# A transformer block on eight cores: row scale of x taken from its transposed form, rotation sums on VectorE, scores of tile 1 in banks of their own, attention stage in another order

## The chip, the cores and the metric

The kernel runs on the 8 cores of one Trainium2 chip, and each core works alone on its own 256 tokens (plus 64 of the tokens before them). Every core has a TensorE (PE in the rows), a VectorE (DVE), a ScalarE (ACT), a GpSimd (POOL) and a SyncE (SP), which issues the transfers. Each engine runs its own list of instructions in order and waits on semaphores for the others. The metric is the device time in microseconds of the slowest core; lower is better.

## What is computed

The reference is one layer of a hybrid block, in fp32, over x of 2048 x 1024:

```python
h = rms_norm(x, norm_mix_pre)
z = h @ w_in        # q (8x64), k (2x64), v (2x64), sgu u (512), sgu v (512)
q, k = apply_rope(q), apply_rope(k)
a_out = window_sink_attention(q, k, v, attn_sinks)      # chunk of 64 reads itself and the chunk before
g_in = gelu(z[..., o3:])
s_out = spatial_gating(g_in[..., :512], g_in[..., 512:], sgu_ln_g, sgu_ln_b, sgu_w, sgu_b)
mix = concat([rms_norm(a_out, norm_out_attn), rms_norm(s_out, norm_out_sgu)]) @ w_out
x = x + rms_norm(mix, norm_mix_post)
f = swiglu(rms_norm(x, norm_ffn_pre), w_gate, w_up, w_down)
x = x + rms_norm(f, norm_ffn_post)
```

## The kernel before

**Tiles and weights.** A core has two tiles of 128 tokens (t = 0, 1) and a halo of 64 tokens before them. All weights are streamed in pieces of 128 x 1024 fp32 (512 KB) through a ring of 12 slots. Each piece is split into a high and a low part: ScalarE writes `w_hi` (`split_hi`, L356, or L354 for the output projection), then VectorE writes `w_lo` = raw minus high (`split_lo`, L555, or L551 for the output projection, whose pieces are also multiplied by a gain). Every product is then three matmuls (`three`, L807 to L809): high with high, high with low, low with high. A k step of a projection is six matmuls, three for each tile; a piece serves two k steps.

**Stages on TensorE**, in its written order (from L998): the k and v projection `KVZ` (pieces 0 and 1), the q projection (Q0, four pieces, banks `S34`), the gate input V (V0, four pieces, banks `V56`), the other half U (U0, four pieces, banks `Z01`), the output projection (WO0, eight pieces, banks `MIX`: `S34` for tile 0, `Z01` for tile 1), then gate and up in 11 groups (`gate_up`) and the down projection. Between the k steps stand the small pieces of attention: `turn_k`, `turn_q` (transposes of the rotated k and q), `scores`, `turn_probs` (transposes of the probabilities), `weighted` (probabilities with values), `spatial` (gMLP product), `turn_mix` (transposes of the mixed input). The output projection runs first with the attention half of its input (`out_upper`, pieces WO0 to WO0+3), then with the other (`out_lower`, WO0+4 to WO0+7). `turn_h2` transposes the input of the feed-forward, two k steps before the end of `out_lower`; `gate_up(0, 0)` follows.

**Around it.** The row scale of x (`rstdx`) is made from squares of x in token form, which is loaded for this (`xtok`, `xtok_halo`; ScalarE L363, GpSimd `row_scale`). ScalarE's `values` (L372) scales v with it, and VectorE's `rope_products` (L562, L568) scale and rotate k and q; GpSimd adds the two rotation products (`rotate_k` L282, `rotate_q` L288). VectorE's `keys`, `maxima`, `probs_copy`, `attended`, `mix_A`, `norm_stats`, `normed`, `gate`, `mix_B`, `mix_lo` and ScalarE's `exps`, `squares_A`, `gelu_v`, `mix_hi` serve attention and gating. GpSimd computes three products of 128 x 1024 for later, `xg` for each tile (L322) and `gpg` (L323), and small row scales for all stages. `mix_gained` on VectorE waits for `xg` and `gpg`.

Both tiles' scores lie in `S34`, so `scores(1)` waits until the probabilities of tile 0 have been copied out. The order on each engine is written out by hand as a list of calls (TensorE from L998, ScalarE from L456, VectorE from L718, GpSimd from L307, SyncE from L223), and a semaphore counts in that order: `piece_ready(p)` waits until all pieces up to p have been split.

Of the kernel before, what the change touches and what calls it, by code (L numbers as in the profile page):

```python
# [8 lines left out]
ALU = mybir.AluOpType  # L9
# [48 lines left out]
def build_kernel(nc, weights, xt, x_tok, gains, post_mix, pre_ffn, post_ffn, sinks, ln_g, ln_b, sgu_wt, sgu_bt,  # L58
# [15 lines left out]
    xtok = [at(f"xtok{t}", 116 + 4 * t, [D]) for t in range(TILES)] + [at("xtok_halo", 150, [D])]  # L74
# [21 lines left out]
    probs, probsT = at("probs", 202.5, [NH * P]), at("probsT", 206.5, [NH * P])  # L96
# [20 lines left out]
    mhalf, eps = small("mhalf", 3), small("eps", 3)  # L117
    ssx, msx, rstdx = small("ssx", 3), small("msx", 3), small("rstdx", 3)
# [17 lines left out]
    KVZ = [Z01[:, 0, 0:2 * KVW], Z01[:, 1, 0:2 * KVW], KH[:, 0:2 * KVW]]  # L136
    MIX = [S34, Z01]
# [8 lines left out]
    gains_in, cs_in, consts_in, posts_in = sem("gains_in"), sem("cs_in"), sem("consts_in"), sem("posts_in")  # L146
    xT_in = [sem(f"xT_in{k}") for k in range(KD)]
    xtok_in = [sem(f"xtok_in{t}") for t in range(3)]
# [7 lines left out]
    ssx_done, msx_done, rstdx_ready = sem("ssx_done"), sem("msx_done"), sem("rstdx_ready")  # L156
# [49 lines left out]
    with block:  # L206

        @block.sync
        def _(e):
# [19 lines left out]
            for t in (0, 1, HALO):  # L229
                e.dma_start(xtok[t][:, :], x_tok[t, :, :]).then_inc(xtok_in[t], 16)  # L230
            e.dma_start(cs[:, :, :], rope).then_inc(cs_in, 16)
            for p in range(V0, RING):
                load_piece(p)
            for dst, src in ((sinkb, sinks), (bias, halo_bias), (sgub, sgu_bt), (lng, ln_g), (lnb, ln_b)):
                e.dma_start(dst[:, :], src).then_inc(consts_in, 16)
            e.dma_start(sgu_w[:, :, :], sgu_wt).then_inc(consts_in, 16)
            load_piece(RING)
            load_piece(RING + 1)
            for dst, src in ((postm, post_mix), (gpg, pre_ffn), (postf, post_ffn)):
                e.dma_start(dst[:, :], src).then_inc(posts_in, 16)  # L240
            for p in range(RING + 2, NPIECES):
                load_piece(p)
# [8 lines left out]
        def _(e):  # L251
# [3 lines left out]
            e.memset(eps[:, :], EPS).then_inc(pool_consts, 1)  # L255
            e.wait_ge(zeroed, 1)
            e.affine_select(out=ident[:, :], in_=ident[:, :], compare_op=ALU.not_equal, fill=1.0,
                            base=0, pattern=[[-1, P]], channel_multiplier=1).then_inc(pool_consts, 1)
            e.wait_ge(pool_consts, 3)
# [19 lines left out]
            def rotate_k(t):  # L279
                cols = (slice(AW, AW + P), slice(0, P), slice(P, 2 * P))[t]  # L280
                e.wait_ge(rope_mul, t + 1)
                e.tensor_tensor(krot[t][:, :], ropeA[:, cols], ropeB[:, cols], ALU.add).then_inc(rot_done, 1)  # L282

            def rotate_q(t):

                e.wait_ge(rope_mul, 3 + t + 1)
                qv = "p (kv i d) -> p kv i d"
                e.tensor_tensor(qrot[t][:, :].rearrange("p (i kv d) -> p kv i d", kv=KVH, d=HD),  # L288
                                ropeA[:, 0:AW].rearrange(qv, kv=KVH, d=HD),
                                ropeB[:, 0:AW].rearrange(qv, kv=KVH, d=HD), ALU.add).then_inc(rot_done, 1)  # L290

# [15 lines left out]
            row_scale(ssx[:, :], ssx_done, 3, msx[:, :], msx_done, rstdx[:, :], rstdx_ready)  # L307
            for t in range(3):
                rotate_k(t)
            for t in range(TILES):  # L310
                rotate_q(t)

            e.wait_ge(consts_in, 16 * 6)

            e.wait_ge(rot_done, 3 + TILES)
# [3 lines left out]
            e.wait_ge(posts_in, 16 * 3)  # L319
            for t in range(TILES):  # L320
                e.wait_ge(xtok_in[t], 16)
                e.tensor_tensor(xg[t][:, :], xtok[t][:, :], gpg[:, :], ALU.mult).then_inc(xg_done, 1)  # L322
# [7 lines left out]
            for t in range(TILES):  # L330
                row_scale_halves(t, ssm, ssm_done, em, em_done, msm, rstdm, rstdm_ready)
# [804 lines left out]
```

## Time and profile before

| | before |
|---|---|
| device time, median of 3 runs | 289.71 us (288.2 to 291.98) |
| span of the profiled execution (its slowest core) | 286.5 us |
| spans of the 8 cores | 283.3 to 286.5 us |
| TensorE busy | 271.3 us, 95% |
| VectorE busy | 172.5 us, 60% |
| ScalarE busy | 140.5 us, 49% |
| GpSimd busy | 32.0 us, 11% |
| weights and inputs read | 51.54 MB, 184 GB/s over the span |

The span runs from the first to the last instruction on the slowest core. A row of the timeline gives the start in us, the duration in us (for "x2" that of all of them together), the engine, the line, what is written from what, and in brackets how long the engine had been idle and who released it. TensorE's instructions overlap, so the distance between two starts says more than a duration.

### The profile page before, as it was taken

How to read it: one execution, taken by the hardware profiler on the slowest of the kernel's cores; microseconds unless marked ns; L12 is line 12 of the kernel's file. 1: busy time of each engine (PE TensorE's matmuls, PEld its weight loads, DVE VectorE, ACT ScalarE, POOL GpSimd, SP SyncE). 2: the span in 40 equal slices, each digit the busy share in tenths (PEclk: the TensorE clock that was granted, in tenths of full speed). 3: DMA queues.
4: the chain of work that ended last, by engine and by line, in shares of the span. 5: the costliest groups of instructions: out<-in, count | busy, mean ns of one | idle time of the engine just before them, and what ended most of it. 6: DMA issues, size and time to landing. Idle time of an engine off the chain costs nothing.

```text
span 286.5 us, 3515 instructions; the slowest of 8 cores (283.3 to 286.5 us)
## 1 busy us (share of the span) xinstructions
PE 271.3 (95%) x1370; PEld 225.2 (79%) x1370; DVE 172.5 (60%) x215; ACT 140.5 (49%) x223; POOL 32.0 (11%) x47
## 2 busy tenths in 40 slices
PE   6799979959999999999999999999999999999992
PEld 5788858747888888888888888888888888888881
DVE  0842997988679897654664556456645389430222
ACT  2847565676365649444543553455435196410100
POOL 1001452905022120000000000000000000000101
PEclk9799999977999999999999999999999999999999
DMA  5999999951071844825527437357275756600011
GB/s 151 298 328 339 308 322 329 340 180 68 5 239 56 288 131 169 276 82 230 210 90 288 141 155 292 86 210 240 69 279 165 253 176 206 204 23 0 2 73 73
DMA packets 16720, 52.82 MB, mean 184 GB/s; under 512 B 2368, under 2 KB 3520, under 8 KB 16704
## 3 DMA queue, kind: packets, MB, share of 16 engines
q1 hardware_dynamic: 16560, 52.59, 53.9%
q8 instruction: 11, 0.18, 0.3%
q14 instruction: 5, 0.04, 0.1%
q10 hardware_dynamic: 144, 0.01, 0.0%
HBM read 51.54 MB, written 1.05 MB: 184 GB/s over the span
## 4 chain that ended last, share of the span: by engine, by line
PE 79%; DMA 5%; SPq 4%; DVE 4%; ACT 3%; POOL 2%; issue 2%; DVEq 0%; POOLq 0%; ACTq 0%
PE S L809 11%; PE S L807 11%; PE S L808 11%; PE V L809 8%; PE V L807 8%; PE V L808 8%; PE Z L807 6%; PE Z L809 6%; PE Z L808 6%; DMA w_raw<-weights 5%; POOL qrot L288 2%; SPq L221 1%; ACT probs L386 1%; DVE w_lo L551 1%; DVE ropeB L568 1%
## 5 line engine op out<-in xcount | busy, mean ns | idle before, releaser
L555 DVE TENSOR_TENSOR w_lo<-w_raw,w_hi 128x1024 fp32r<-128x1024 f32 x78 | 93.2, 1235 | 22.9 <-ACT w_hi L356 22.8
L356 ACT ACTIVATE w_hi<-w_raw 128x1024 fp32r<-128x1024 f32 x78 | 78.2, 1052 | 12.4 <-DMA w_raw<-weights 12.4
L807 PE MATMUL V<-w_hi,h2T_hi 128*128 128x512 f32 x96 | 38.0, 396 | 0.0
L809 PE MATMUL V<-w_hi,h2T_lo 128*128 128x512 f32 x96 | 37.5, 390 | 0.0
L808 PE MATMUL V<-w_lo,h2T_hi 128*128 128x512 f32 x96 | 37.4, 390 | 0.0
L807 PE MATMUL S<-w_hi,h2T_hi 128*128 128x512 f32 x80 | 31.6, 395 | 0.0
L809 PE MATMUL S<-w_hi,h2T_lo 128*128 128x512 f32 x80 | 31.2, 390 | 0.0
L808 PE MATMUL S<-w_lo,h2T_hi 128*128 128x512 f32 x80 | 31.2, 390 | 0.0
L809 PEld LDWEIGHTS V<-w_hi,h2T_lo 128*128 128x128 f32 x96 | 18.0, 188 | 3.9
L808 PEld LDWEIGHTS V<-w_lo,h2T_hi 128*128 128x128 f32 x96 | 18.0, 188 | 3.6
L807 PEld LDWEIGHTS V<-w_hi,h2T_hi 128*128 128x128 f32 x96 | 18.0, 188 | 3.6
L443 ACT ACTIVATE sil<-V,rstdy 128x256 f32<-128x256 f32 x12 | 5.6, 475 | 30.4 <-PE V L809 30.4
L700 DVE SCALAR_TENSOR_TENSOR act<-V,rstdy,sil 128x256 f32<-128x256 f32 x12 | 5.7, 483 | 21.6 <-ACT sil L443 21.6
L272 POOL TENSOR_TENSOR ef<-ssf,eps 128x1 f32<-128x1 f32 x2 | 0.4, 190 | 161.9 <-ACT squares L453 161.9
L443 ACT ACTIVATE sil<-S,rstdy 128x256 f32<-128x256 f32 x10 | 4.8, 475 | 27.4 <-PE S L809 27.4
L809 PEld LDWEIGHTS S<-w_hi,h2T_lo 128*128 128x128 f32 x80 | 15.0, 188 | 3.2
L808 PEld LDWEIGHTS S<-w_lo,h2T_hi 128*128 128x128 f32 x80 | 15.0, 188 | 3.0
L807 PEld LDWEIGHTS S<-w_hi,h2T_hi 128*128 128x128 f32 x80 | 15.0, 188 | 3.0
L807 PE MATMUL Z<-w_hi,actT_hi 128*128 128x512 f32 x44 | 17.2, 391 | 0.0
L809 PE MATMUL Z<-w_hi,actT_lo 128*128 128x512 f32 x44 | 17.1, 389 | 0.0
L808 PE MATMUL Z<-w_lo,actT_hi 128*128 128x512 f32 x44 | 17.1, 389 | 0.0
L809 PE MATMUL S<-w_hi,actT_lo 128*128 128x512 f32 x44 | 17.1, 389 | 0.0
(196 smaller groups left out, 495.5 us busy)
## 6 DMA issues: line engine op xcount, KB each, us to landing
w_raw<-weights SPq DMA_DIRECT2D x86, 512.0 KB, 4.6
xT<-xt SPq DMA_DIRECT2D x8, 160.0 KB, 6.2
w_raw<-weights SPq DMA_DIRECT2D x4, 256.0 KB, 6.3
xtok<-x_tok SPq DMA_DIRECT2D x2, 512.0 KB, 13.4
out<-y SPq DMA_DIRECT2D x4, 256.0 KB, 2.1
xtok_halo<-x_tok SPq DMA_DIRECT2D x1, 512.0 KB, 14.7
postm<-post_mix SPq DMA_DIRECT2D x1, 512.0 KB, 10.3
gpg<-pre_ffn SPq DMA_DIRECT2D x1, 512.0 KB, 11.5
```

Of the source, the lines that this page charges most:

```text
L221: e.dma_start(xT[:, k, :], xt[:, k, :]).then_inc(xT_in[k], 16)
L288: e.tensor_tensor(qrot[t][:, :].rearrange("p (i kv d) -> p kv i d", kv=KVH, d=HD), ropeA[:, 0:AW].rearrange(qv, kv=KVH, d=HD), ropeB[:, 0: ...
L356: ins = e.activation(w_hi[s][:, :], w_raw[s][:, :], ACT.Copy)
L386: ins = e.activation(probs[:, chunk(h)], S34[:, h // PAIRS, chunk(h % PAIRS)], ACT.Exp, bias=mneg[t][:, h:h + 1], scale=HD ** -0.5, accum_ ...
L443: e.activation(sil[t][:, :], FF[n % 4][:, 0:GW], ACT.Silu, scale=rstdy[:, t:t + 1]).then_inc(sil_done, 1)
L551: e.scalar_tensor_tensor(out=w_lo[s][:, :], in0=w_raw[s][:, :], scalar=gain[:, c:c + 1], in1=w_hi[s][:, :].bitcast(F32), op0=ALU.mult, op1 ...
L555: e.tensor_tensor(w_lo[s][:, :], w_raw[s][:, :], w_hi[s][:, :].bitcast(F32), ALU.subtract).then_inc(w_split, 1)
L568: ins = e.scalar_tensor_tensor(out=rb[:, :, a, :], in0=zz[:, :, 1 - a, :], scalar=r, in1=c[:, :, 32 + 32 * a:64 + 32 * a].to_broadcast([P, ...
L700: e.scalar_tensor_tensor(out=act[t][:, :], in0=FF[n % 4][:, GW:2 * GW], scalar=rstdy[:, t:t + 1], in1=sil[t][:, :], op0=ALU.mult, op1=ALU. ...
L807: e.matmul(out_ap, lhi, rhi, start=start, stop=False)
L808: e.matmul(out_ap, lhi, rlo, start=False, stop=False)
L809: return e.matmul(out_ap, llo, rhi, start=False, stop=stop)
```

## The change

1. **Row scale.** ScalarE squares x in its transposed form (`square_x`, eight of 128 x 320), GpSimd sums the eight into `xsum` (seven additions of 128 x 320), TensorE sums over the partitions with three matmuls against a column of ones (`sum_x`, after k step 1 of q), VectorE scales and adds epsilon (`mean_x`), GpSimd takes the power. The three ScalarE squares of 128 x 1024 and the load of the halo's tokens are gone.
2. **Rotation sums.** The five additions of `rotate_k` and `rotate_q` move from GpSimd to VectorE, behind the products.
3. **Banks.** Scores, probabilities and their transposes of tile 0 lie in `Z01`, those of tile 1 in `S34`, with a buffer of probabilities for each tile. `scores(1)` waits for no copy; the U projection, which accumulates in `Z01`, waits for both copies of tile 0.
4. **Order.** All engines' lists change. GpSimd's `xg` and `gpg` come after its row scales for attention and gating; the loads of `xtok` and of the gains for them come after WO0+3.

The core of the diff. First the buffers and banks, and SyncE's loads:

```diff
-    xtok = [at(f"xtok{t}", 116 + 4 * t, [D]) for t in range(TILES)] + [at("xtok_halo", 150, [D])]
+    xtok = [at(f"xtok{t}", 116 + 4 * t, [D]) for t in range(TILES)]
...
+    SC = [Z01, S34]
...
-            for t in (0, 1, HALO):
-                e.dma_start(xtok[t][:, :], x_tok[t, :, :]).then_inc(xtok_in[t], 16)
...
+            for p in range(WO0, WO0 + 4):
+                load_piece(p)
+            for t in range(TILES):
                 e.dma_start(xtok[t][:, :], x_tok[t, :, :]).then_inc(xtok_in[t], 16)
```

GpSimd's list:

```diff
-            row_scale(ssx[:, :], ssx_done, 3, msx[:, :], msx_done, rstdx[:, :], rstdx_ready)
-            for t in range(3):
-                rotate_k(t)
-            for t in range(TILES):
-                rotate_q(t)
...
-            e.wait_ge(posts_in, 16 * 3)
-            for t in range(TILES):
-                e.wait_ge(xtok_in[t], 16)
-                e.tensor_tensor(xg[t][:, :], xtok[t][:, :], gpg[:, :], ALU.mult).then_inc(xg_done, 1)
-            e.tensor_tensor(gpg[:, :], postm[:, :], gpg[:, :], ALU.mult).then_inc(gpg_done, 1)
+            for k in range(1, KD):
+                e.wait_ge(sq_done, k + 1)
+                if k > 1:
+                    e.wait_ge(xsum_done, k - 1)
+                e.tensor_tensor(xsum[:, :], (xsum if k > 1 else sq[0])[:, :], sq[k % 4][:, :],
+                                ALU.add).then_inc(xsum_done, 1)
+            e.wait_ge(msx_done, 1)
+            e.tensor_tensor(rstdx[:, :], msx[:, :], mhalf[:, :], ALU.pow).then_inc(rstdx_ready, 1)
...
             scale_B(0)
             scale_B(1)
+            e.wait_ge(posts_in, 16 * 3)
+            for t in range(TILES):
+                e.wait_ge(xtok_in[t], 16)
+                e.tensor_tensor(xg[t][:, :], xtok[t][:, :], gpg[:, :], ALU.mult).then_inc(xg_done, 1)
+            e.wait_ge(xg_done, TILES)
+            e.tensor_tensor(gpg[:, :], postm[:, :], gpg[:, :], ALU.mult).then_inc(gpg_done, 1)
```

VectorE's list:

```diff
-            split_lo(V0)
+            mean_x()
             for t in range(3):
                 rope_k(t)
+            split_lo(V0)
             split_lo(V0 + 1)
+            keys()
+            split_lo(V0 + 2)
             rope_q(0)
-            split_lo(V0 + 2)
-            keys()
             rope_q(1)
             split_lo(V0 + 3)
+            maxima(0)
             split_lo(U0)
+            maxima(1)
             split_lo(U0 + 1)
-            maxima(0)
+            probs_copy(0)
```

TensorE's list, behind the V projection and in the output projection:

```diff
+            turn_probs(0)
             u_banks = [Z01[:, t, :] for t in range(TILES)]
+            e.wait_ge(pTa_done, 1)
+            e.wait_ge(pTv_done, 1)
...
+            spatial(0)
             out_upper(0, range(0, 2))
-            spatial(0)
             spatial(1)
-            out_upper(0, range(2, 3), lambda: turn_mix(0, 1))
-            out_upper(0, range(3, 4))
+            turn_mix(0, 1)
+            out_upper(0, range(2, 4))
```

What the new lists put where, at three places. The first is VectorE around the first piece of V, whose low part is written from slot 6 (`w_lo_79`). Before:

```order
L555 TENSOR_TENSOR w_lo_78<-w_raw_66,w_hi_54 128x1024
L555 TENSOR_TENSOR w_lo_79<-w_raw_67,w_hi_55 128x1024
L562 SCALAR_TENSOR_TENSOR ropeA<-Z,rstdx,cs 128x128
L568 SCALAR_TENSOR_TENSOR ropeB<-Z,rstdx,cs 128x2x32 x2
L562 SCALAR_TENSOR_TENSOR ropeA<-Z,rstdx,cs 128x128
L568 SCALAR_TENSOR_TENSOR ropeB<-Z,rstdx,cs 128x2x32 x2
```

And of the changed kernel, on the same engine at the same place:

```order
L568 TENSOR_TENSOR w_lo_78<-w_raw_66,w_hi_54 128x1024
L588 TENSOR_SCALAR msx<-T 128x3
L575 SCALAR_TENSOR_TENSOR ropeA<-Z,rstdx,cs 128x128
L581 SCALAR_TENSOR_TENSOR ropeB<-Z,rstdx,cs 128x2x32 x2
L598 TENSOR_TENSOR krot_126<-ropeA,ropeB 128x128
L575 SCALAR_TENSOR_TENSOR ropeA<-Z,rstdx,cs 128x128
L581 SCALAR_TENSOR_TENSOR ropeB<-Z,rstdx,cs 128x2x32 x2
L598 TENSOR_TENSOR krot_127<-ropeA,ropeB 128x128
L575 SCALAR_TENSOR_TENSOR ropeA<-KH,rstdx,cs 128x128
L581 SCALAR_TENSOR_TENSOR ropeB<-KH,rstdx,cs 128x2x32 x2
L598 TENSOR_TENSOR krot_128<-ropeA,ropeB 128x128
L568 TENSOR_TENSOR w_lo_79<-w_raw_67,w_hi_55 128x1024
```

The split of the first V piece has moved from ahead of the three rotations of k to behind them, and each rotation has its addition with it.

The second place is VectorE in the output projection, where `w_lo_75` to `w_lo_78` are WO0 to WO0+3 and `mixT_lo_104` (`mixT_lo_105` before) is the low part of tile 1's transposed attention. Of the changed kernel:

```order
L656 TENSOR_SCALAR aO_146<-aO_146,rsA 128x512
L564 SCALAR_TENSOR_TENSOR w_lo_75<-w_raw_63,gain,w_hi_51 128x1024
L564 SCALAR_TENSOR_TENSOR w_lo_76<-w_raw_64,gain,w_hi_52 128x1024
L690 TENSOR_TENSOR mixT_lo_104<-T,mixT_hi_102 128x512
L564 SCALAR_TENSOR_TENSOR w_lo_77<-w_raw_65,gain,w_hi_53 128x1024
L564 SCALAR_TENSOR_TENSOR w_lo_78<-w_raw_66,gain,w_hi_54 128x1024
L564 SCALAR_TENSOR_TENSOR w_lo_79<-w_raw_67,gain,w_hi_55 128x1024
L679 SCALAR_TENSOR_TENSOR sB_113<-V,sgub,gu_111 128x128 x4
```

Before, the same engine had split WO0 to WO0+3 ahead of `norm_stats`, and here it stood at WO0+4 and WO0+5:

```order
L551 SCALAR_TENSOR_TENSOR w_lo_79<-w_raw_67,gain,w_hi_55 128x1024
L631 TENSOR_SCALAR aO_141<-aO_141,rsA 128x512
L551 SCALAR_TENSOR_TENSOR w_lo_80<-w_raw_68,gain,w_hi_56 128x1024
L663 TENSOR_TENSOR mixT_lo_105<-T,mixT_hi_103 128x512
L652 SCALAR_TENSOR_TENSOR sB_114<-V,sgub,gu_112 128x128 x4
```

The splits of WO0+2 and WO0+3 now stand behind `mixT_lo_104`, which on ScalarE and TensorE depends on `turn_mix(0, 1)`; in TensorE's list that stands behind the first two chunks of `out_upper` and the second `spatial`.

The third place is GpSimd's list around the large products. Before:

```order
L316 MEMSET sgu_w 64x4x64
L322 TENSOR_TENSOR xg_116<-xtok_91,gpg 128x1024
L322 TENSOR_TENSOR xg_117<-xtok_92,gpg 128x1024
L323 TENSOR_TENSOR gpg<-postm,gpg 128x1024
L265 TENSOR_TENSOR msA<-ssA,eps 128x1
```

Of the changed kernel:

```order
L275 TENSOR_TENSOR msB<-ssB,eps 128x1
L277 TENSOR_TENSOR rsB<-msB,mhalf 128x1
L327 TENSOR_TENSOR xg_115<-xtok_91,gpg 128x1024
L327 TENSOR_TENSOR xg_116<-xtok_92,gpg 128x1024
L329 TENSOR_TENSOR gpg<-postm,gpg 128x1024
L282 TENSOR_TENSOR em<-ssm,eps 128x1
```

The three products have moved from ahead of the first row scale of attention to behind the last one of the gating branch.

## Rows read from the trace of the kernel before

**Rows 1.** The page, parts 1 and 2: TensorE's busy time; its granted clock.

```profile
PE 271.3 (95%) x1370; PEld 225.2 (79%) x1370; DVE 172.5 (60%) x215; ACT 140.5 (49%) x223; POOL 32.0 (11%) x47
...
PEclk9799999977999999999999999999999999999999
```

**Rows 2.** Waits of TensorE: who waited, for whom, us in total, times, longest.

```profile
PE Z L807 <- DVE hx_lo L536: 2.9, 1, 2.9
PE KH L908 <- DVE aO L631: 1.7, 1, 1.7
PE T L849 <- POOL qrot L288: 1.6, 2, 0.8
...
PE S L875 <- ACT probs L386: 1.3, 2, 0.7
```

**Rows 3.** Windows: stretch, length, busy us by engine, granted clock, DMA share, GB/s.

```profile
9.50:13.50 4.00, 4.00 (x23) 4.00 (x22) 3.58 (x8) 3.13 (x6) 0.00 (x0) 0.57 1.02 321
57.40:69.13 11.73, 8.66 (x57) 6.64 (x57) 10.63 (x21) 8.11 (x23) 2.63 (x5) 0.71 0.33 108
...
95.20:282.00 186.80, 185.80 (x845) 153.49 (x843) 102.40 (x111) 83.04 (x111) 4.60 (x12) 1.00 0.47 166
```

**Rows 4.** Timeline of TensorE: first instructions of the stages.

```profile
19.70 0.50 PE L807 MATMUL S<-w_hi,hx_hi 128*128 128x512 f32 x1 [0.62 <-DVE w_lo L555]
...
30.72 0.39 PE L807 MATMUL V<-w_hi,hx_hi 128*128 128x512 f32 x1
...
39.44 1.10 PE L866 MATMUL S<-kT,qT 64*64 64x128 f32 x32
...
83.15 0.48 PE L807 MATMUL S<-w_hi,mixT_hi 128*128 128x512 f32 x1
...
92.81 1.03 PE L952 MATMUL V<-ident,h2n 128*128 128x128 f32 x8
...
95.06 0.40 PE L807 MATMUL V<-w_hi,h2T_hi 128*128 128x512 f32 x1
```

**Rows 5.** Groups of VectorE by form, 0 to 90 us: count, busy us, mean ns.

```profile
L555 DVE TENSOR_TENSOR w_lo<-w_raw,w_hi 128x1024 fp32r<-128x1024 f32 x16 | 20.1, 1288 | 8.9 <-ACT w_hi L356 8.8
...
L663 DVE TENSOR_TENSOR mixT_lo<-T,mixT_hi 128x512 fp32r<-128x512 f32 x2 | 1.4, 692 | 2.8 <-ACT mixT_hi L417 2.8
```

**Rows 6.** Timeline of VectorE.

```profile
28.53 1.23 DVE L555 TENSOR_TENSOR w_lo<-w_raw,w_hi 128x1024 fp32r<-128x1024 f32 x1 [5.08 <-ACT w_hi L356]
30.05 0.35 DVE L562 SCALAR_TENSOR_TENSOR ropeA<-Z,rstdx,cs 128x128 f32<-128x128 f32 x1 [0.29 <-ACT vA L372]
...
33.62 0.75 DVE L562 SCALAR_TENSOR_TENSOR ropeA<-S,rstdx,cs 128x512 f32<-128x512 f32 x1 [0.42 <-POOL krot L282]
34.29 0.87 DVE L568 SCALAR_TENSOR_TENSOR ropeB<-S,rstdx,cs 128x256 f32<-128x256 f32 x2
...
44.24 1.22 DVE L600 TENSOR_REDUCE mraw<-S 128x8 f32<-128x1024 f32 x1
...
51.01 2.87 DVE L551 SCALAR_TENSOR_TENSOR w_lo<-w_raw,gain,w_hi 128x1024 fp32r<-128x1024 f32 x1 [0.23 <-ACT w_hi L354]
...
82.14 1.28 DVE L551 SCALAR_TENSOR_TENSOR w_lo<-w_raw,gain,w_hi 128x1024 fp32r<-128x1024 f32 x1
...
89.56 1.28 DVE L671 TENSOR_TENSOR mg<-S,gpg 128x512 f32<-128x512 f32 x2
```

**Rows 7.** Timeline of GpSimd.

```profile
27.12 0.87 POOL L267 TENSOR_TENSOR rstdx<-msx,mhalf 128x3 f32<-128x3 f32 x1
30.86 0.46 POOL L282 TENSOR_TENSOR krot<-ropeA,ropeB 128x128 f32<-128x128 f32 x1 [2.87 <-DVE ropeB L568]
...
48.05 4.75 POOL L322 TENSOR_TENSOR xg<-xtok,gpg 128x1024 f32<-128x1024 f32 x2 [6.30 <-DMA postf<-post_ffn]
52.76 3.39 POOL L323 TENSOR_TENSOR gpg<-postm,gpg 128x1024 f32<-128x1024 f32 x1
...
79.63 1.48 POOL L267 TENSOR_TENSOR rsB<-msB,mhalf 128x1 f32<-128x1 f32 x1
```

## What the change was predicted to do

> **What bounds the kernel now.** I read the page first: TensorE is busy 271.3 of 286.5 us [rows 1]. Then the windows: from 95.20 to 282.00 it is busy 185.8 of 186.8 us at full clock [rows 3], so whatever the change does to the moment at which the feed-forward starts goes to the end one for one. That moment, the first matmul of `gate_up(0, 0)`, is 95.06 [rows 4]. The profiled execution spans 286.5 us and the median of the runs is 289.71, 3.2 more. I work out the shift of 95.06 and add it to 289.71.
>
> Up to there TensorE loses time in two ways. Its waits behind the q projection's start are 1.7 (`turn_mix` for `mix_A`), 1.6 (`turn_q` for GpSimd's sums) and 1.3 us (`turn_probs` for the exponentials) [rows 2], 4.6 together. And from 57.40 to 69.13 the mean granted clock is 0.71 [rows 3], part of the stretch at the lower level (1.2 instead of 2.4 GHz): 0.29 x 11.73 = 3.4 us. Each wait costs some 0.2 more than its row shows, since matmuls before and after it no longer overlap; with six of them I put the loss at 9.2 us. That is all a better order could win, and the question is what the new order waits for instead.
>
> **Prices.** 48 matmuls of q take 30.72 - 19.70 = 11.0 us [rows 4]: a k step 1.36, a chunk's three matmuls 0.68. A split on VectorE is 1.22 to 1.28 alone, some 1.14 to 1.2 from start to start [rows 5, 6]. A 512-column low part is 0.69, 0.6 start to start [rows 5]. The two products for q take 33.62 to 35.16, 1.54 [rows 6]. Scores take 1.1 [rows 4]. The new adds of 128 x 320 on GpSimd stand between 0.46 for 128 columns and 4.75 / 2 = 2.37 for 1024 [rows 7]: 0.87 each on a straight line, 6.1 for seven.
>
> **Start of V.** The three ScalarE squares of 1024 columns go and eight of 320 come, fewer columns in all, in gaps where ScalarE waits for loads: nothing, for the first q piece is still late from its load, and half a us if that cover is gone. GpSimd's 6.1 us of adds interleave with VectorE's splits, which ended at 28.53 - 5.08 = 23.45 [rows 6]; I let them end at 25.0 (bounds 23.5 and 26). Then `mean_x` 0.2, the power 0.87 [rows 7], five value copies 1.7 (the gap from the power's end, 27.99, to VectorE's 30.05 bounds them at 2.06) [rows 6, 7]: 27.9. Each rotation was 30.86 - 30.05 = 0.8 up to GpSimd's start [rows 6, 7] and now has its addition behind it; I take 1.0 (bounds 0.9 and 1.3), three are 3.0. Only then comes the split of the first V piece, 1.2: 32.2, where before it was done at 29.76, ahead of TensorE's 30.72. TensorE would be there at 31.2 (0.3 for `sum_x`, bounded by 0 and 0.5, and 0.15 for a slower first split). **Wait 1.0**; it also hides any lateness of `sum_x`.
>
> **V and scores.** From V's start: k step and `turn_k` 1.6, `keys` 0.95, a split 1.14, `rope_q(0)` 1.54 + 0.1 + 0.6 = 2.25 (the addition by the 0.6 of 512 columns), so `turn_q(0)` can run 6.0 behind the start; TensorE reaches it after 4.35. **Wait 1.7**, and 0.45 for `turn_q(1)`: 2.15 against 1.6 before. The addition is cheaper than on GpSimd, but VectorE starts it late. `scores(1)` no longer waits; that is a true gain, which replaces the 1.3 us at `turn_probs(1)` by 0.15.
>
> **U waits for the copies.** U accumulates in the bank of tile 0's scores. From the end of `scores(0)` VectorE does `maxima(0)` 2.4 (its reduction alone is 1.22 [rows 6]), a split 1.14, `maxima(1)` 1.6, a split 1.14, two copies 1.25: 7.5. TensorE has k step, scores, two k steps and `turn_probs`, 5.8. **Wait 1.75**, against none before. `weighted(1)` then waits 0.35 for `mix_A(0)`, which stands ahead of `probs_copy(1)` on VectorE.
>
> **Output projection.** WO0 is split behind `normed` and `mix_A(1)`: **wait 0.95**. WO0+2 is split behind `mix_lo(0, 1)`, and that hangs on `turn_mix(0, 1)`: ScalarE's high part 0.6, the low part 0.6, the split 1.28, latencies 0.1. **Wait 2.55**, which no speed elsewhere hides, since TensorE has nothing between. `turn_mix(1, 0)` waits 0.2.
>
> Sum of the new waits: 1.0 + 2.15 + 0.15 + 1.75 + 0.35 + 0.95 + 2.55 + 0.2 = 9.1, with `sum_x` and the slower first split 9.55, against 9.2. So `out_lower` starts at 83.15 + 0.4 = 83.5: the gains of the reordering are used up by it.
>
> **GpSimd's large products.** Here is the term that decides. They took 2.37 each at 48.05, where VectorE was partly idle. The split at 51.01 took 2.87 instead of 1.28 [rows 6]: it began to work when the second `xg` ended at 52.80, and `gpg` took 3.39 from 52.76 [rows 7], its 2.37 and the 1.0 until that split ended. So a GpSimd product and a VectorE instruction with two inputs in SBUF take turns, one whole instruction each. Now the three products start when the second `rsB` is done: 79.63 + 1.48 = 81.1 before [rows 7], 81.6 here. `mix_B(1)` gets in first (0.4, 82.05). Then in turn: `xg` to 84.4, split WO0+6 to 85.65, `xg` to 88.0, split WO0+7 to 89.2, `gpg` to 91.55, four feed-forward splits to 96.1, `mix_gained` 1.2 (1.28 [rows 6]) to 97.3, `h2` 0.7 and 0.65. TensorE waits 0.75 for WO0+6 and 2.85 for WO0+7, has ten chunks more (6.8) to 96.7, and waits 1.4 for `h2`: `turn_h2` begins at 98.1, not 92.81, and with the second half at 98.75, its 0.4 and the two chunks (1.46) `gate_up` starts at 100.6. **Shift 5.5 us.** Bounds: nothing from the products if they lie in VectorE's gaps, then +0.6; all three in the way twice over, +8.
>
> The Trainium skill (SBUF — State Buffer, section on the two separate sides) says that the port pair shared by VectorE and GpSimd is an exclusive lock for a whole instruction, and gives about 115 ns for a handover. The 2.87 us of rows 6 agree. By its figure three handovers would add an estimated 0.35 us to the shift.
>
> **Clock.** It fell after a wait of 2.9 us (0.57 from 9.50) and in the 4.5 us in which TensorE waited most (0.71) [rows 2, 3]. The waits of 2.55 and 2.85 are of that size. After the first, VectorE and GpSimd set the pace up to 89.2, so a slow TensorE costs nothing. After the second, four to five us at the lower level cost 1.7 to 2.7, of which the 1.4 in front of `h2` covers most: 0.3 to 1.3, I take 0.8.
>
> **Forecast.** 5.5 + 0.8 = 6.3: 289.7 + 6.3 = 296.0 us; its own range 293.5 to 298.5. Chance 0.45.
>
> **Rivals.**
> - *The products don't hold the path*: they run while VectorE waits or works from PSUM. For it: `mix_lo`, `gate` and `mix_gained` read PSUM. Against it: the splits of WO0+6, WO0+7 and four more stand right there. Shift 0.6, no clock loss of weight: 290.3. With waits of V and U somewhat smaller or larger, 288.5 to 292.5. Chance 0.34.
> - *An earlier fall of the clock*: in V or U, after waits of 1.7 and 1.75 us, TensorE paces all others, and 2.7 us of loss stay. Against it: 1.6 us in two waits at 37 to 41 us left the clock at full [rows 1, 2]. 296.0 + 2.7 = 298.7. Chance 0.15.
> - *Faster*: VectorE keeps ahead, so that the waits for the V piece, the q sums, the copies and WO0 vanish and only the 2.55 at WO0+2 is left, and the products hide. Then -9.2 + 0.45 + 2.55 = -6.2: 283.5. It decides once all new waits together are under 3.4 us (9.2 - 5.8). Against it stand four places where VectorE's list puts the needed instruction behind others. Chance 0.06.
>
> **Numbers.** A measurement of this kernel can tell about 2%, 5.8 us, from no change, so the bounds are 283.9 and 295.5. The forecast's case lies above the upper bound for three fifths of its chance (0.27), the clock's wholly (0.15), and 0.04 of the second: 0.46. Faster 0.06; within 2% 0.48. The range leaves out the faster case and the tails of the others: 289 to 299.5.
>
> **What the profile would show.** The first V matmul near 32.2, released by `w_lo`; waits at `turn_q(0)` (1.7) and at U's start for a copy of `probsT` (1.75); at WO0+2 a wait of 2.5 for `w_lo`, with VectorE idle before `mixT_lo`. `xg` from about 82, splits of 3 us and more beside it, and waits of 3 us for WO0+7 and 1 to 2 for `h2n`. `gate_up` at 100 or 101 and from there a busy TensorE. I am wrong if TensorE's wait for WO0+7 is under 1 us, or if the start of U waits for nothing.

## The result and the profile after

The changed kernel takes **297.06 us** in the median of 4 runs (296.25 to 298.21), the kernel before beside it 289.02 (4 runs): ratio 1.0257, 95% interval 1.0221 to 1.0294, a loss of 8.0 us (7.4 against the 289.71 from which the forecast started). The profiled execution spans 294.5 us on its slowest core, 8.0 more than before. In some executions one or both dies were granted a lower clock and took some per cent longer, so every time in this document is from executions without that, except in e9 to e12, where all were so and the kernel before itself took 308.36 us; the rows of e4 are from cores of a mixed execution that kept their clock.

The page of the changed kernel, parts 1 and 2 as in [rows 1]:

```profile
PE 273.9 (93%) x1376; PEld 226.5 (77%) x1376; DVE 179.0 (61%) x221; ACT 139.1 (47%) x225; POOL 30.9 (10%) x49
...
PEclk9999999999797999999999999999999999999999
```

TensorE's waits, as in [rows 2] (who waited, for whom, us in total, times, longest):

```profile
PE S L835 <- DVE w_lo L564: 6.8, 4, 2.6
PE Z L835 <- DVE hx_lo L549: 3.4, 1, 3.4
PE T L883 <- DVE qrot L607: 1.8, 2, 1.5
...
PE Z L835 <- DVE probsT L639: 1.3, 1, 1.3
```

The waits for `mix_A` and for the exponentials are gone; four waits of 6.8 us for split pieces of the output projection stand in their place, and 1.3 us in front of U. The windows, as in [rows 3] (busy us of PE, PEld, DVE, ACT, POOL; granted clock; DMA share; GB/s):

```profile
9.50:13.50 4.00, 4.00 (x20) 4.00 (x21) 3.31 (x7) 3.71 (x9) 0.94 (x1) 1.00 1.05 327
...
76.00:80.00 4.00, 4.00 (x13) 3.12 (x13) 3.36 (x11) 2.58 (x6) 0.73 (x2) 0.67 0.00 0
...
87.00:91.00 4.00, 1.23 (x5) 0.48 (x3) 4.00 (x3) 3.32 (x4) 3.24 (x1) 1.00 0.75 236
91.00:95.00 4.00, 3.48 (x10) 2.80 (x11) 4.00 (x5) 0.69 (x2) 0.44 (x1) 0.66 0.00 1
...
101.00:290.00 189.00, 187.92 (x857) 155.33 (x855) 103.62 (x112) 84.81 (x115) 4.60 (x13) 1.00 0.52 164
```

From 101 us on TensorE is as full as before [rows 3]. From 87 to 91 VectorE is busy all 4.00 us, GpSimd 3.24, TensorE 1.23. TensorE's timeline beside [rows 4]:

```profile
31.56 0.39 PE L835 MATMUL V<-w_hi,hx_hi 128*128 128x512 f32 x1
...
50.80 0.47 PE L835 MATMUL Z<-w_hi,hx_hi 128*128 128x512 f32 x1 [1.29 <-DVE probsT L639]
...
68.00 0.47 PE L835 MATMUL S<-w_hi,mixT_hi 128*128 128x512 f32 x1 [0.93 <-DVE w_lo L564]
...
74.94 0.54 PE L835 MATMUL S<-w_hi,mixT_hi 128*128 128x512 f32 x1 [2.60 <-DVE w_lo L564]
...
85.66 0.48 PE L835 MATMUL S<-w_hi,mixT_hi 128*128 128x512 f32 x1
...
88.20 0.47 PE L835 MATMUL S<-w_hi,mixT_hi 128*128 128x512 f32 x1 [0.91 <-DVE w_lo L564]
91.52 0.47 PE L835 MATMUL S<-w_hi,mixT_hi 128*128 128x512 f32 x1 [2.39 <-DVE w_lo L564]
100.73 1.03 PE L979 MATMUL V<-ident,h2n 128*128 128x128 f32 x8
102.98 0.40 PE L835 MATMUL V<-w_hi,h2T_hi 128*128 128x512 f32 x1
```

`gate_up(0, 0)` starts at 102.98 instead of 95.06: 7.9 of the 8.0 us are lost by then. `out_lower` starts at 85.66 instead of 83.15, so 2.5 are lost before it and 5.4 between it and the feed-forward. Who held VectorE there (its timeline, as in [rows 6], and below it GpSimd's, as in [rows 7]):

```profile
73.00 0.69 DVE L690 TENSOR_TENSOR mixT_lo<-T,mixT_hi 128x512 fp32r<-128x512 f32 x1 [3.94 <-ACT mixT_hi L417]
...
82.10 2.62 DVE L686 TENSOR_SCALAR sB<-sB,rsB 128x512 f32<-128x512 f32 x1 [0.43 <-POOL rsB L277]
84.64 0.68 DVE L690 TENSOR_TENSOR mixT_lo<-KH,mixT_hi 128x512 fp32r<-128x512 f32 x1
85.24 2.81 DVE L564 SCALAR_TENSOR_TENSOR w_lo<-w_raw,gain,w_hi 128x1024 fp32r<-128x1024 f32 x1
...
88.58 2.79 DVE L564 SCALAR_TENSOR_TENSOR w_lo<-w_raw,gain,w_hi 128x1024 fp32r<-128x1024 f32 x1
91.30 4.62 DVE L568 TENSOR_TENSOR w_lo<-w_raw,w_hi 128x1024 fp32r<-128x1024 f32 x4
```

```profile
82.04 4.94 POOL L327 TENSOR_TENSOR xg<-xtok,gpg 128x1024 f32<-128x1024 f32 x2
87.05 3.24 POOL L329 TENSOR_TENSOR gpg<-postm,gpg 128x1024 f32<-128x1024 f32 x1
```

While `xg` and `gpg` run, the three VectorE instructions with all their inputs in SBUF are stretched: `mix_B(1)` from 0.49 to 2.62, the splits of WO0+6 and WO0+7 from 1.28 to 2.8. The low parts, which read one input from PSUM, keep their 0.68, and the four splits behind 91.30 are back at 1.15 from start to start.

**What the slowest core hides.** The kernel before has one late core: its q projection starts at 19.70 on core 5, at 17.0 to 17.8 on the seven others of the execution of [rows 4] (17.11 on core 3). After the change all eight start at 18.5 to 20.0. Core 3 of before, TensorE and VectorE:

```profile
17.11 0.50 PE L807 MATMUL S<-w_hi,hx_hi 128*128 128x512 f32 x1 [1.02 <-DVE w_lo L555]
```

```profile
13.06 1.13 DVE L536 SCALAR_TENSOR_TENSOR hx_lo<-xT,gain,hx_hi 128x320 fp32r<-128x320 f32 x2
15.83 2.36 DVE L555 TENSOR_TENSOR w_lo<-w_raw,w_hi 128x1024 fp32r<-128x1024 f32 x2 [1.64 <-ACT w_hi L356]
```

Core 2 of after, TensorE, VectorE and GpSimd:

```profile
18.54 0.50 PE L835 MATMUL S<-w_hi,hx_hi 128*128 128x512 f32 x1 [0.48 <-DVE w_lo L568]
```

```profile
14.44 2.22 DVE L549 SCALAR_TENSOR_TENSOR hx_lo<-xT,gain,hx_hi 128x320 fp32r<-128x320 f32 x2
17.02 6.23 DVE L568 TENSOR_TENSOR w_lo<-w_raw,w_hi 128x1024 fp32r<-128x1024 f32 x4 [0.36 <-ACT w_hi L356]
```

```profile
14.23 6.81 POOL L308 TENSOR_TENSOR xsum<-xsum,sq 128x320 f32<-128x320 f32 x5 [0.26 <-ACT sq L365]
```

The last two low parts of x take 2.22 instead of 1.13, and the first q piece is split 1.2 us later: ScalarE reaches it behind the new squares, and VectorE takes turns with GpSimd's additions. Medians over the eight cores: V starts at 30.6 instead of 28.7, `out_lower` at 84.8 instead of 81.8, `gate_up` at 101.9 instead of 93.7.

The cores also differ at the other end. From 91 to 95 us the clock falls on five cores of the changed kernel and stays at 1.00 on cores 4, 5 and 6. Core 4, its window and two rows of TensorE:

```profile
91.00:95.00 4.00, 4.00 (x19) 3.29 (x18) 4.00 (x5) 1.31 (x5) 0.44 (x1) 1.00 0.02 4
```

```profile
98.27 1.03 PE L979 MATMUL V<-ident,h2n 128*128 128x128 f32 x8
...
100.52 0.39 PE L835 MATMUL V<-w_hi,h2T_hi 128*128 128x512 f32 x1
```

From the start of `out_lower` to `gate_up` these three cores take 15.7 us and the five others 17.3 to 17.5, against 11.9 on all cores before. So of the 5.4 us lost there on the slowest core, 3.75 come without any fall of the clock, and the fall adds some 1.65.

### The profile page after: what moved, and what is told of

Same layout as the page of the kernel before. It is cut to its first block, busy times and chain, and to the rows that moved or that the text cites. A ratio compares the mean times of both kernels' runs of the same rounds, so it can differ in the third digit from the quotient of the medians.

```text
span 294.5 us, 3545 instructions; the slowest of 8 cores (292.0 to 294.5 us)
## 1 busy us (share of the span) xinstructions
PE 273.9 (93%) x1376; PEld 226.5 (77%) x1376; DVE 179.0 (61%) x221; ACT 139.1 (47%) x225; POOL 30.9 (10%) x49
## 4 chain that ended last, share of the span: by engine, by line
PE 80%; DVE 12%; DMA 2%; issue 2%; ACT 1%; POOL 1%; DVEq 0%; POOLq 0%; ACTq 0%
PE S L835 12%; PE S L836 12%; PE S L837 12%; PE V L837 8%; PE V L835 8%; PE V L836 8%; PE Z L835 6%; PE Z L836 5%; PE Z L837 5%; DVE w_lo L564 3%; DMA gain<-gains 2%; DVE w_lo L568 1%; DVE sB L686 1%; PE KH L1010 1%; DVE mixT_lo L690 1%
## 5 line engine op out<-in xcount | busy, mean ns | idle before, releaser
L568 DVE TENSOR_TENSOR w_lo<-w_raw,w_hi 128x1024 fp32r<-128x1024 f32 x78 | 93.7, 1242 | 14.2 <-ACT w_hi L356 14.2
L836 PEld LDWEIGHTS V<-w_lo,h2T_hi 128*128 128x128 f32 x96 | 18.1, 188 | 3.6
## 6 DMA issues: line engine op xcount, KB each, us to landing
gpg<-pre_ffn SPq DMA_DIRECT2D x1, 512.0 KB, 15.4
postf<-post_ffn SPq DMA_DIRECT2D x1, 512.0 KB, 17.7
```

The costliest lines, as they stand in the source:

```text
L568: e.tensor_tensor(w_lo[s][:, :], w_raw[s][:, :], w_hi[s][:, :].bitcast(F32), ALU.subtract).then_inc(w_split, 1)
L836: e.matmul(out_ap, lhi, rlo, start=False, stop=False)
```

## The experiments

Two theories were on trial. *Turns*: a GpSimd product and a VectorE instruction with its inputs in SBUF alternate, one whole instruction each, and TensorE pays for it behind `out_lower`. *Waits*: the loss comes from VectorE's new order, above all from WO0+2 behind `mix_lo(0, 1)`, and the products are hidden. Where no other kernel is named, an edit is one of the changed kernel.

**e1: the products moved to where VectorE waits.**

```
             scale_A(1)
-            scale_B(0)
-            scale_B(1)
+            e.wait_ge(w_split, WO0 + 2 - KV_PIECES)
             e.wait_ge(posts_in, 16 * 3)
...
+            scale_B(0)
+            scale_B(1)
```

> The changed kernel with GpSimd's three products of 128 x 1024 moved ahead of the row scales of the gating branch, behind a wait until WO0+1 has been split (about 69 us), where VectorE idles for 3.9 us. Turn theory: a GpSimd product and a VectorE split take turns, whole instructions each, so the products cost where splits are urgent. Then the waits at WO0+6 and WO0+7 (0.9 and 2.4 us) go, the splits beside the products are 2 us and more long near 74 to 79 us, some 2 us of wait come up at WO0+3, and the time is 292 to 294 us. Rival, order alone: the products cost nothing and the waits at WO0+6 and WO0+7 come from where the splits stand: within 1 us of the changed kernel (296 to 298).

Measured: 293.38 us (292.38 to 293.83), ratio to before 1.0141 (1.0097 to 1.0185). That is 3.7 less than the changed kernel, as the turns have it. On all eight cores `out_lower` to `gate_up` takes 12.8 us instead of 15.7 to 17.5. `gate_up` starts at 100.06 and the wait for WO0+7 falls from 2.39 to 0.61. The price shows where `gpg` now meets the splits of WO0+2 to WO0+4, 5.83 us instead of 3.67 (VectorE, then GpSimd):

```profile
72.54 5.83 DVE L565 SCALAR_TENSOR_TENSOR w_lo<-w_raw,gain,w_hi 128x1024 fp32r<-128x1024 f32 x3
```

```profile
72.84 3.25 POOL L328 TENSOR_TENSOR gpg<-postm,gpg 128x1024 f32<-128x1024 f32 x1
```

A new wait of 1.45 us at WO0+3 follows, and from 76 to 80 us the clock is at 0.50, the lower level throughout.

**e2: the wait at WO0+2 taken away.**

```
-            mix_lo(0, 1)
             split_lo(WO0 + 2)
             split_lo(WO0 + 3)
+            mix_lo(0, 1)
```

> The changed kernel with VectorE's low part of tile 1's transposed attention behind the splits of WO0+2 and WO0+3 and not ahead of them. Order theory: TensorE's wait of 2.6 us at WO0+2 goes, and with it the fall of the clock behind it (76 to 80 us at 0.67); all that follows comes earlier: 293 to 295 us. Rival: the wait only moves on to the gating branch or to mix_B and less than 1 us is won (296 to 297.5).

Measured: 295.32 us (294.78 to 295.42), ratio 1.0209 (1.017 to 1.0249). The 2.6 us of wait are gone, the clock is 1.00 from 76 to 80 us, and only 1.7 us come out: a new wait of 1.25 us for `gelu_u` (L407) has come, and the waits for WO0+6 and WO0+7 are 1.15 and 2.39, with the clock at 0.54 from 91 to 95. In the median `out_lower` starts 2.3 us earlier than in the changed kernel and `gate_up` only 0.9, as all eight cores now have the second fall (0.52 to 0.82 from 91 to 95 us). This lies between what the two theories gave; the wait was real, and worth less than its length.

**e3: the kernel before, with only its products late.** In the kernel of before the three products stand behind `scale_B(1)`.

> The kernel before with one edit: GpSimd's three products behind all its row scales for attention and gating, as in the changed kernel. Turn theory: splits of WO0 at 51 to 57 us are no longer slowed (up to 2 us won), but the products meet the splits of WO0+7 and of the first feed-forward pieces and delay the transposes of h2 by 5 to 7 us: 292 to 295 us, splits of 2.5 us and more at 82 to 90 us. Rival, the products are hidden there: 287 to 289.5 us.

Measured: **287.2 us**, ratio 0.9926 (0.9884 to 0.9968): not slower but faster. The turn theory as I had put it missed, and the time is the rival's. VectorE's timeline, then GpSimd's:

```profile
51.41 1.29 DVE L552 SCALAR_TENSOR_TENSOR w_lo<-w_raw,gain,w_hi 128x1024 fp32r<-128x1024 f32 x1 [0.23 <-ACT w_hi L355]
...
79.52 2.82 DVE L552 SCALAR_TENSOR_TENSOR w_lo<-w_raw,gain,w_hi 128x1024 fp32r<-128x1024 f32 x1
...
82.86 6.23 DVE L556 TENSOR_TENSOR w_lo<-w_raw,w_hi 128x1024 fp32r<-128x1024 f32 x4
```

```profile
76.33 4.93 POOL L328 TENSOR_TENSOR xg<-xtok,gpg 128x1024 f32<-128x1024 f32 x2
```

The turns are all there (2.82 and 6.23), but TensorE waits only 0.8 us for the stretched `mix_B(1)`, 0.49 for a split and 0.80 for `h2n`. So the products are not hidden, as the rival had it: `out_lower` to `gate_up` takes 13.9 us on every core instead of 11.9. The late place wins more than these 2.0 elsewhere: the split that took 2.87 in [rows 6] takes 1.29, the fall of the clock of [rows 3] comes on no core, and in the median it takes 33.5 us from V to WO0 instead of 38.9, of which `out_upper` gives back 1.8. In this order VectorE splits WO0+6 before `mix_B(1)` and only WO0+7 during the products, one piece further ahead than in the changed kernel, and the turns eat that lead. So the theory became a *lead* theory: turns cost only that by which they exceed VectorE's lead, here 2.0 us.

**e4: the products cut in two.** Each product of 1024 columns becomes two of 512; the work is the same, the turns are shorter.

```
+                for a in range(2):
+                    ins = e.tensor_tensor(xg[t][:, half(a)], xtok[t][:, half(a)], gpg[:, half(a)], ALU.mult)
```

> The changed kernel with each of the three GpSimd products cut into two instructions of 512 columns. Turn theory: VectorE waits for one of 1.2 us at a time instead of 2.4, so WO0+7 is split some 2 to 3 us earlier and the time is 294 to 296 us; slowed splits last about 2.4 us instead of 2.8. Rival, both engines share bandwidth: slowed splits last as long as before and the time stays at 296.5 to 298.

Measured: 293.82 and 294.01 us, ratio 1.0165 (1.0103 to 1.0226). The split of WO0+6 on core 1:

```profile
83.81 1.70 DVE L568 SCALAR_TENSOR_TENSOR w_lo<-w_raw,gain,w_hi 128x1024 fp32r<-128x1024 f32 x1
```

1.70 instead of 2.81. The split waits for the rest of the product under way and then needs its own 1.28: that rest is 0.6 us here (the half of `xg` ends at 84.43) and 1.7 in the changed kernel (85.24 to 86.97). WO0+7 is split at 87.75 instead of 91.37, and 3 us come back. The next three splits meet the last half of `xg` and the halves of `gpg` and take 2.31, which is nearer to the 2.4 expected. One and the same split beside the same work lasts 1.70 to 2.31 here and 2.8 in the changed kernel, by how much of an instruction it has to wait for; engines that shared bandwidth would not make that difference. This is the most direct evidence that the unit of the turn is the instruction. The Trainium skill (SBUF — State Buffer, section on the two separate sides) calls it an exclusive lock held for a whole instruction; the 1.70 and 2.81 agree.

**e5: lead given to WO0+5 to WO0+7.** Their splits go one place forward on VectorE, ahead of `gate(0)`, `mix_B(1)` and `mix_lo(1, 1)`; the products stay late.

```
             split_lo(WO0 + 4)
+            split_lo(WO0 + 5)
             gate(0)
...
-            split_lo(WO0 + 5)
+            split_lo(WO0 + 6)
             mix_B(1)
             mix_lo(1, 0)
-            split_lo(WO0 + 6)
-            mix_lo(1, 1)
             split_lo(WO0 + 7)
+            mix_lo(1, 1)
```

> The changed kernel with VectorE's splits of WO0+5, +6 and +7 each one place earlier (ahead of gate, mix_B(1) and the last mix_lo, the order of the kernel before); GpSimd's products stay late. Lead theory: the late products cost so much only because TensorE needs WO0+6 and WO0+7 as soon as they are split; one piece further ahead, the wait for WO0+7 falls from 2.4 to about 1 us and the one for WO0+6 goes, and the time is 294 to 295.5 us. Rival, the products themselves cost 4 us wherever VectorE is busy: the same waits move to h2 and the time stays at 296.5 to 298.

Measured: 294.3 and 294.81 us, so some 2.5 under the changed kernel, with nothing moved on GpSimd. `mix_B(1)` and the split of WO0+7 still take 2.63 and 2.81, yet TensorE waits 0.49 us for WO0+7 instead of 2.39, and not at all for WO0+6:

```profile
89.94 0.47 PE L835 MATMUL S<-w_hi,mixT_hi 128*128 128x512 f32 x1 [0.49 <-DVE w_lo L564]
```

That is the lead theory's case. The rival has a part of it: waits of 0.5 us for `mix_B(1)` and 0.8 for `h2n` have come, and `out_lower` to `gate_up` takes 13.9 us, the same 2.0 over the kernel before as in e3. Two runs give no interval.

**e6: e1 and e2 together.**

> Both edits of the first two experiments: products in the gap (3.7 us won alone) and the low part behind WO0+3 (1.7 us won alone). If the two causes are separate, 5 to 6 us are won: 291 to 292.5 us. If the products now meet the splits of WO0+2 and WO0+3, which no longer leave VectorE idle, only 3.5 to 4.5: 292.5 to 293.5.

Measured: 289.94 us in one run. That is 7.1 under the changed kernel, more than the 5.4 of both edits added. The first matmul of `gate_up` lies in the median of the eight cores at 98.2 in e1, 101.0 in e2 and 95.6 here: 3.7, 0.9 and 6.2 before the changed kernel's 101.9. The windows show what the sum left out (columns as above):

```profile
76.00:80.00 4.00, 2.93 (x12) 2.08 (x12) 2.99 (x11) 2.28 (x5) 3.84 (x5) 1.00 0.26 58
...
91.00:95.00 4.00, 4.00 (x23) 3.37 (x22) 3.73 (x6) 1.12 (x3) 0.73 (x2) 1.00 0.00 0
```

In e1 the clock fell in the first of these stretches on five cores, in e2 in the second on all eight, and here in neither on any. The longest wait of TensorE behind the start of V is 1.5 us here; it was 2.7 in e1 and 2.4 in e2. So each edit alone left a wait behind which a fall could come, and the two don't simply add.

**e7 and e8: splits ahead everywhere.** The new order with the WO splits ahead of the work that holds them up (WO0 to WO0+2 behind U0+3, the rest as in e5, `rope_q(0)` ahead of `keys()`; ScalarE's list is changed to match), with the products late (e7) and early, ahead of `scale_B(0)` (e8).

```
             split_lo(U0 + 3)
+            split_lo(WO0)
+            split_lo(WO0 + 1)
+            split_lo(WO0 + 2)
             mix_A(0)
...
-            split_lo(WO0)
-            split_lo(WO0 + 1)
-            mix_lo(0, 1)
-            split_lo(WO0 + 2)
             split_lo(WO0 + 3)
             split_lo(WO0 + 4)
+            mix_lo(0, 1)
+            split_lo(WO0 + 5)
```

> The changed kernel with VectorE and ScalarE a few pieces ahead: WO0 to WO0+2 are split in the 3.7 us in which VectorE waited for mix_A(0), WO0+3 and +4 ahead of the low part, WO0+5 to +7 one place earlier, the rotation of q ahead of keys, the copies of tile 0's probabilities ahead of the split of U0+1, gelu_u ahead of mix_hi(0, 1). GpSimd's products stay late. Lead theory: the waits of 0.9 and 2.6 us at WO0 and WO0+2, 1.8 us at turn_q, most of the 3.3 us at WO0+6 and +7 and at least one fall of the clock (1.3 to 1.7 us) go: 284 to 288 us, faster than the kernel before. Rival, products cost by themselves: 290 to 292.

> The same as e7_ahead_products_late but with the three products ahead of the gating branch's row scales (from about 64 us, no wait). Lead theory: with VectorE ahead their place hardly matters: within 1.5 us of that run, 283.5 to 288 us. Rival: 3 to 4 us faster than that run, as in the first experiment.

Measured: 288.2 us, ratio 0.995 (0.9925 to 0.9974), and 288.4, ratio 0.9955 (0.9933 to 0.9977). With VectorE ahead the place of the products makes 0.2 us, where in the changed kernel it made 3.7. That does not mean that they are free. TensorE's longest wait for what they stretch, in e7 for `mix_B(1)` and in e8 for `mixT_lo` behind two splits of 3.4 us each:

```profile
79.50 0.66 PE L935 MATMUL T<-ident,sB 128*128 128x128 f32 x4 [0.83 <-DVE sB L686]
```

```profile
74.05 0.50 PE L835 MATMUL Z<-w_hi,mixT_hi 128*128 128x512 f32 x1 [2.21 <-DVE mixT_lo L690]
```

In e7 0.49 us for WO0+7 and 0.75 for `h2n` follow, 2.1 in all. The stages by the median of the eight cores, in us:

| | V to WO0 | WO0 to `out_lower` | `out_lower` to `gate_up` | V to `gate_up` |
|---|---|---|---|---|
| before | 38.9 | 14.0 | 11.9 | 64.9 |
| changed | 36.5 | 17.7 | 17.3 | 71.5 |
| e1 | 36.6 | 18.3 | 12.8 | 67.7 |
| e3 | 33.5 | 15.9 | 13.9 | 63.2 |
| e5 | 36.5 | 18.6 | 13.9 | 68.9 |
| e7 | 34.0 | 15.4 | 13.9 | 63.3 |
| e8 | 34.0 | 17.3 | 11.9 | 63.2 |

So the products cost some 2 us in either place, behind `out_lower` in e7 and ahead of it in e8, and what no run shows is a kernel in which they cost nothing. Both kernels end half a per cent under the kernel before, e7 just above what was expected of it. From V on they are 1.6 us faster than before, but their V starts 2 us later: the q projection begins at 18.35 to 19.86 on the cores of e7.

**e9 to e12** stand beside 308.36 us for the kernel before. Their times can only be set against each other; what they tell is in their rows.

**e9: the five rotation sums back on GpSimd**, in VectorE's new order.

```
+            for t in range(TILES):
+                e.wait_ge(rope_mul, 3 + t + 1)
+                e.tensor_tensor(qrot..., ropeA..., ropeB..., ALU.add).then_inc(rot_done, 1)
```

> The changed kernel with one part undone: the five rotation sums are on GpSimd again; everything else, VectorE's new order too, is as changed. Theory (the move of the sums to VectorE is a gain of its own, which the new order hides): rope_q(0) and rope_q(1) stand next to each other, and rope_q(1) may not overwrite ropeA before GpSimd has added; GpSimd's addition of 512 columns is about 1.2 us alone and was 2.18 beside a split, where VectorE's is 0.69. turn_q(0) then waits about 2.0 instead of 1.46 us and turn_q(1) 1.5 to 2 instead of 0.32: the kernel is 1.5 to 2.5 us slower than the changed one, 298.5 to 299.5. Rival (the sums are hidden either way, since TensorE has a k step between the two turns): waits as in the changed kernel, 296.5 to 297.5.

Measured: 320.32 us, beside 316.98 for e10, which has the sums on VectorE. GpSimd, then TensorE (core 4):

```profile
37.45 1.26 POOL L320 TENSOR_TENSOR qrot<-ropeA,ropeB 128x512 f32<-128x512 f32 x1 [6.84 <-DVE ropeB L591]
```

```profile
38.76 0.75 PE L886 MATMUL T<-ident,qrot 128*128 128x128 f32 x4 [1.67 <-POOL qrot L320]
```

The second addition takes 2.18 us, and TensorE waits 2.1 to 3.3 us at the two turns on the eight cores, against 1.8 in the changed kernel and 1.1 in e10. On cores 0, 1 and 3, which in e9 and e10 had nearly the same clock from V to U (0.87 to 0.88 and 0.86), that stretch takes 22.1 and 20.1 us. So in the new order the sums are better on VectorE, by some 2 us at that clock; at full clock no run shows it, and against the 1.6 us that TensorE waited in the kernel before [rows 2] the 1.8 are no gain.

**e10: the first V piece split first**, ahead of `mean_x` and the rotations.

> The changed kernel with the split of the first V piece ahead of mean_x and the rotations on VectorE, and its high part ahead of the values on ScalarE, as before. The prediction put a wait of 1.0 us at V's start down to this split's late place. The changed kernel's trace shows no wait there (V starts at 31.56, the split starts at 29.59), so by the trace this gives nothing: 296.5 to 297.5, V still starting at about 31.5. If the prediction's step were right in substance and only hidden in the profiled execution, it would give 1.0 us: 296.0.

Measured: 316.98 us, 1.028 times the kernel before beside it. VectorE splits the piece at about 23.5 instead of 29.3, and V starts no earlier: 11.6 to 12.0 us behind q on the four cores whose clock was at 0.98 or more, where the changed kernel has 11.6 to 11.8. Its place costs nothing.

**e11 and e12: the last feed-forward split behind `h2(0, .)`**, in the kernel of e7 and in that of e3.

> The kernel of e7 with the split of the last first-layer piece (FF0 + 3) moved behind h2(0, .) on VectorE. In e7 TensorE's one wait after the output projection's start of more than half a microsecond that is left behind the products is 0.8 us for h2n, and the four splits ahead of mix_gained end at 89.5. With one split (1.2 to 2 us) less ahead of it, h2n is ready 1.2 us earlier. Theory: the wait of 0.8 us goes and nothing new comes, since that piece is needed last: 287.5 to 288.0. Rival: TensorE waits for the piece itself (w_lo at its first use) as much as it had for h2n: 288.5 to 289.

> The kernel of e3 (before, with the three products behind scale_B(1)) with the same move of the split of FF0 + 3 behind h2(0, .). Theory: the 0.8 us that TensorE waits for h2n in e3 goes: 286.3 to 286.8, which is 1.0 to 1.3% under the kernel before. Rival: the wait moves to the piece: 287.0 to 287.6.

Measured: 307.98 and 307.55 us, ratios of medians 0.999 and 0.997, too rough to tell from e7 and e3. The trace of e11 tells why no gain was to come (TensorE, then VectorE):

```profile
97.43 0.47 PE L837 MATMUL V<-w_hi,h2T_hi 128*128 128x512 f32 x1 [0.92 <-DVE h2T_lo L709]
```

```profile
94.33 2.35 DVE L568 TENSOR_TENSOR w_lo<-w_raw,w_hi 128x1024 fp32r<-128x1024 f32 x2
96.61 1.28 DVE L709 TENSOR_TENSOR h2T_lo<-V,h2T_hi 128x512 fp32r<-128x512 f32 x2
```

The wait for `h2n` is gone and 0.92 us for `h2T_lo` have come, in e12 too: two splits now stand between `h2n` and the low part. Neither theory had named that place.

## Why it came out so, step by step

The prediction was 296.0 us (shift 6.3); measured are 297.06 and 8.0. The 8.0 are from the 289.02 beside it; TensorE's timeline, by which the sum was made, also gives 7.9. The sum's two halves fared differently.

**Up to `out_lower`: predicted +0.4, measured +2.5.** This step failed. Piece by piece, on the slowest cores:

- *V starts at 32.2, after a wait of 1.0.* V starts at 31.56, 0.8 later than before, and nothing waits there on any core. VectorE's splits of q end at 23.9, not 25, the rotations at 29.7, and the piece is done at 30.8. The test of e10 confirms that the split's place is free.
- *The squares and additions cost nothing.* Wrong for seven of eight cores. I sized it on the one core whose start was late anyway (q at 19.70), where there was slack. In the median V starts 1.9 us later: 1.4 of it before q, 0.6 at `sum_x`, for which I had 0.3. This was read from eight traces each of both kernels and of e7; no run took the squares away alone. Starts also scatter from one execution to the next: in e3, which starts as the kernel before, q begins at 16.8 to 21.2 (median 18.1) and V at 29.4 in the median, and by that execution the loss at V is 1.2.
- *The new waits.* `turn_q` 1.7 + 0.45: measured 1.46 + 0.32. U 1.75: 1.29. WO0 0.95: 0.93. WO0+2 2.55: 2.60, with VectorE idle 3.94 us before `mixT_lo` as said. These held to half a us each.
- *The credit of 9.2 us for old losses.* This is the term that missed most. From V to WO0 it took 38.4 us before and 36.4 after. With the measured waits there (4.25) the old losses gone were 6.2, not 9.2. Of the 3.0 too much, 1.0 is the 0.2 beside each wait, which I gave to the old waits and to none of the five new ones here, and another 0.2 is a sixth old wait where [rows 2] have five. Then the clock: 3.4 spread 0.71 over all of the 11.73 us. The low stretch, in the columns of [rows 3], lies behind the wait for `mix_A`:

```profile
61.00:67.90 6.90, 6.16 (x45) 4.82 (x44) 5.87 (x13) 5.98 (x12) 1.72 (x4) 0.51 0.07 28
```

  TensorE was busy for 6.16 us of it at half the clock, which makes 3.0, so 0.4 was too much. The other 1.4 stay unexplained.
- *The first fall of the clock costs nothing.* From 76 to 80 us it was 0.67, and TensorE was busy for all 4.00. From WO0 to `out_lower` it took 3.6 us more than before, of which the wait explains 2.8. What a fall is worth there shows in e4, whose code is the changed kernel's up to the products. Its cores 1 and 5 enter the output projection at 67.68 and 67.84; on core 1 the clock is 1.00 from 75 to 79 us, on core 5 0.59; and `out_lower` starts at

```profile
83.95 0.50 PE L839 MATMUL S<-w_hi,mixT_hi 128*128 128x512 f32 x1
```

```profile
85.50 0.48 PE L839 MATMUL S<-w_hi,mixT_hi 128*128 128x512 f32 x1
```

  which is 16.3 us and 17.7 behind: 1.4 for the fall. In the changed kernel TensorE would have gained less without it, as it would then have met the stretched `mix_B(1)`, which ended at 84.72; `turn_mix(1, 1)` began at 85.30, so I estimate 0.6. I had VectorE pace this stretch, and it nearly did.

**Behind `out_lower`: predicted +5.1 and 0.8 for the clock, measured 5.4 on the slowest core and in the median.** The mechanism held. `xg` starts at 82.04 (predicted 82), the splits take 2.8, TensorE waits 0.91 and 2.39 (0.75 and 2.85 predicted). Handovers, for which the prediction gave an estimate of 0.35 us, cost nothing that shows: the split of WO0+6 ends 1.1 us after the product before it, less than its own 1.28. The two sizes erred in opposite directions: on the three cores without a second fall the products cost 3.75 instead of 5.1, and on the others the fall cost 1.65 instead of 0.8. Two details were otherwise. `mix_B(1)` did not get in first: `xg` began 0.06 us before it, so it took 2.62, WO0+7 was done at 91.37 instead of 89.2, and the feed-forward splits were undisturbed. And TensorE did not wait 1.4 us for `h2`, on no core, with the fall or without: on core 4, without it, the first `h2n` was ready at 96.9 (predicted 98.0), and TensorE came to it only at 98.3 (predicted 96.7), mostly because its `out_lower` had started at 84.9 and not at 83.5.

**The rivals.** *Products don't hold the path* (290.3) fell with e1 and e4: moving or cutting them gave 3 us or more. In e3, e5 and e7, with VectorE a piece or more ahead, they hold it less but still for 2.0 us. *An earlier fall of the clock* came in part, at 76 us and not in V or U. *Faster* did not come. With most of the waits taken away in e7 the new order is 1.6 us faster than the old from V on, and the later start takes that back.

The likeliest time was near partly by luck, because errors of both signs met: the new waits, V's start and the products were put too high, and with the other sign the credit for old losses too high and both falls of the clock too low.

## What to carry to other kernels

Before placing a long SBUF-to-SBUF instruction on GpSimd, look at how far VectorE's work there is ahead of TensorE: turns cost only what goes beyond that lead (3.75 us in the changed kernel, 2.0 with one piece more), and shorter instructions make shorter turns. Size a change at the start of an eight-core kernel on every core's timeline, not on the slowest one, whose lateness may be luck; and count a low clock only over the time in which the engine works. In an order written by hand, put the split that TensorE needs next ahead of whatever hangs on TensorE's own result.

## What the runs showed of the hardware

- Splits and `mix_B(1)`, which read SBUF alone, took turns with the products on GpSimd in every run: 2.6 to 3.4 us where they had to wait for most of a product of 1024 columns (0.49 to 1.28 alone), 1.5 to 2.3 beside 512. Instructions with one input in PSUM kept their 0.68 beside the same products. Not everything that reads SBUF alone waited: in the kernel before, on core 3, `dtot` (two inputs) was held up and `rden` (one input) was not, though `xg` and `gpg` ran beside them without a break from 45.14 to 53.81:

```profile
49.74 1.75 DVE L618 TENSOR_TENSOR dtot<-den,esink 128x8 f32<-128x8 f32 x1
51.52 0.20 DVE L620 RECIPROCAL rden<-dtot 128x8 f32<-128x8 f32 x1
```

- After the start's wait of 3.4 us the clock stayed at 1.00 in the changed kernel's slowest core, and with the same code and the same wait it was 0.59 in e2. Before, after 2.9 us, it was 0.57 [rows 2, 3]. On the eight cores of e7, with waits of up to 3.2 us at the start and none above 1.0 us behind it, it stayed at 1.00 in each of the stretches looked at. So the length of one wait did not settle whether the clock fell; on the cores of e3, e6 and e7, whose waits behind the start of q are at most 0.9, 1.5 and 1.0 us, no fall begins behind it.
- The fall at 76 to 80 us reached 0.50 on two cores of e1 and none on three others of the same execution. Where it came it cost 1.4 us in e4, and the one at 91 to 95 us 1.65 in the changed kernel.
